# The gate product in three passes, and half of a convolution on GpSimd

**Profile.** How to read it: one execution, slowest core, us unless ns; L and a number is a source line. 1 busy time by engine, 2 the same in 40 slices (tenths; PEclk the granted TensorE clock), 3 DMA queues, 4 the chain that set the end, 5 groups by cost and what they waited for, 6 DMA issues and landing times.

```text
span 1835.2 us, 19886 instructions
## 1 busy us (share of the span) xinstructions
PE 1563.3 (85%) x7951; PEld 1111.5 (61%) x7951; DVE 1067.0 (58%) x1781; ACT 512.4 (28%) x684; POOL 523.0 (28%) x559
## 2 busy tenths in 40 slices
PE   4887689999996989998999889577777776987787
PEld 3866579988985789987977558442222222442234
DVE  1453566644547566545497647866766666675553
ACT  2340144433432244433331222022121211212111
POOL 2000000001000000001000003547777776777772
PEclk6898899999998899998999999879999998999999
DMA  9447655555755455554442145999999999999994
GB/s 350 160 138 276 242 215 177 180 195 209 306 184 207 149 207 184 183 190 172 138 138 97 68 150 210 417 357 417 418 418 418 418 418 376 418 416 419 418 419 182
DMA packets 115109, 488.86 MB, mean 266 GB/s; under 512 B 12152, under 2 KB 12288, under 8 KB 98512
## 3 DMA queue, kind: packets, MB, share of 16 engines
q0 software_dynamic: 77424, 284.26, 38.5%
q1 hardware_dynamic: 37600, 203.44, 31.0%
HBM read 486.59 MB, written 1.06 MB: 266 GB/s over the span
## 4 chain that ended last, share of the span: by engine, by line
PE 56%; DMA 14%; DVE 13%; POOL 11%; issue 5%; ACT 1%; SPq 0%; DVEq 0%; POOLq 0%; ACTq 0%
PE G L865 21%; PE G L875 20%; POOL late L494 5%; DMA ybuf<-in_peer_u,mod 5%; PE M L1328 4%; DMA late<-in_peer_v,mod 3%; POOL mod L494 3%; DMA ring<-in_wpack 2%; DMA mod<-in_peer_v,mod 2%; POOL arena L494 2%; PE G L1244 2%; PE T L865 2%; POOL ybuf L494 1%; PE G L920 1%; DVE mod L2052 1%
## 5 line engine op out<-in xcount | busy, mean ns | idle before, releaser
L1416 DVE TENSOR_TENSOR wlo<-ring,whi 128x2048 fp32r<-128x2048 f32 x116 | 265.8, 2292 | 287.3 <-ACT whi L516 287.2
L516 ACT ACTIVATE whi<-ring 128x2048 fp32r<-128x2048 f32 x120 | 229.3, 1911 | 327.9 <-PE G L875 171.8
L1328 PE MATMUL M<-late,cB 128*128 128x512 f32 x480 | 231.8, 612 | 45.6 <-DMA late<-in_peer_v,mod 45.6
L2052 DVE SCALAR_TENSOR_TENSOR late<-late,G 128x1024 f32<-128x1024 f32 x128 | 154.4, 1220 | 101.3 <-DMA late<-in_peer_u,mod 101.2
L1328 PEld LDWEIGHTS M<-late,cB 128*128 128x128 f32 x480 | 83.8, 189 | 191.0 <-DMA late<-in_peer_v,mod 121.1
L804 ACT ACTIVATE cB<-consts,mod 128x128 f32<-128x128 f32 x240 | 90.2, 398 | 351.9 <-PE M L1328 348.8
L1328 PE MATMUL M<-mod,cB 128*128 128x512 f32 x240 | 121.0, 633 | 39.5 <-DMA mod<-in_peer_v,mod 25.7
L494 POOL DMA_INDIRECT late<-in_peer_u,mod x128 | 122.1, 954 | 40.8 <-issue 34.8
L494 POOL DMA_INDIRECT late<-in_peer_v,mod x128 | 121.2, 947 | 39.4 <-issue 28.7
L1328 PEld LDWEIGHTS M<-mod,cB 128*128 128x128 f32 x240 | 43.2, 196 | 114.3 <-DMA mod<-in_peer_v,mod 63.7
L865 PE MATMUL G<-hTl,whi 128*128 128x256 f32 x760 | 108.3, 286 | 0.0
(11 more groups left out here) (378 smaller groups left out, 2546.4 us busy)
## 6 DMA issues: line engine op xcount, KB each, us to landing
ring<-in_wpack SPq DMA_DIRECT2D x192, 1024.0 KB, 5.2
mod<-in_ada_b POOLq DMA_DIRECT2D x4, 512.0 KB, 8.7
arena<-in_norm_g POOLq DMA_DIRECT2D x4, 512.0 KB, 7.5
late<-in_peer_u,mod POOLq DMA_INDIRECT x128, 8.4
late<-in_peer_v,mod POOLq DMA_INDIRECT x128, 8.3
xs<-in_x SPq DMA_DIRECT2D x1, 1024.0 KB, 13.0
arena<-in_wsT POOLq DMA_DIRECT2D x1, 1024.0 KB, 8.1
mod<-in_ln_g POOLq DMA_DIRECT2D x1, 1024.0 KB, 12.4
```

Source lines behind the costliest of these rows:

```text
L516: nc.scalar.activation(whi[:, q % 2, :], ring[:, raw % RING, :], ACT.Copy).then_inc(hi_done, 1)
L1328: ins = nc.tensor.matmul(M[:, nb, :], diags[:, k % DIAGS, :], rowbufs[g % GBUF][:, nb, :], start=(n == 0), stop=(n == NSEL - 1))
L1416: V.tensor_tensor(wlo[:, q % 2, :], ring[:, raw % RING, :], whi[:, q % 2, :].bitcast(F32), ALU.subtract).then_inc(raw_free[raw % RING], 1)
L2052: V.scalar_tensor_tensor(out=row, in0=row, scalar=1.0, in1=G[:, t, :, :], op0=ALU.mult, op1=ALU.mult, accum_out=dots[:, t, n:n + 1]).then_ ...
```

**Starting point.**

- median of 3 runs: 1839.92 us (1836.14 to 1845.18)
- profiled execution: 1837.45 us, span 1835.2 us
- TensorE matmul busy: 1563.3 us (85%)
- VectorE busy: 1067.0 us (58%)
- ScalarE busy: 512.4 us (28%)
- GpSimd busy: 523.0 us (28%)
- VectorE low part of a weight buffer (L1416), mean of 116: 2.29 us

**Task.**

```python
proj = h @ w_in[i]
q, k, v, qi, ki, wi, glu_in, gates = jnp.split(proj, _split_points(), axis=-1)
...
y_att = dsa_attention(q, k, v, qi, ki, wi, rel_bias) @ w_att_out[i]
y_conv = conformer_conv(glu_in, conv_w[i], conv_b[i], conv_ln_g[i], conv_ln_b[i], w_conv_out[i])
g = jax.nn.sigmoid(gates + b_gate[i]).reshape(B, S, N_BRANCH, D)
mixed = g[:, :, 0, :] * y_att + g[:, :, 1, :] * y_conv
x = x + mixed @ w_out[i]
```

**Change tried.** The gate product becomes one of the split ones (fp32r, three passes, 512 columns at a time). Its eight low parts are made by VectorE, its high parts by ScalarE. [...] VectorE keeps the lower two tiles, and its order of work is arranged anew.

```diff
 SPLIT = ("a_qk", "a_v", "a_o", "a_out", "up0", "down0", "b_u", "b_v", "b_out", "up1", "down1", "qi", "qkv", "glu",
-         "out")
+         "gates", "out")
-WIDE = ("a_v", "a_o", "a_out", "b_v", "qkv", "out")
+WIDE = ("a_v", "a_o", "a_out", "b_v", "qkv", "gates", "out")
...
+        tapbuf = carve(arena, 6912, (2, TOK))
...
             pool.wait_ge(sem("dots_done"), 3)
             load(clnb, A["conv_ln_b"].partition_broadcast(P), "l_cln")
+            pool.wait_ge(sem("l_small"), 80)
+            pool.wait_ge(sem("glu_done"), 1)
+            high = ycT[:, 2:4, :]
+            for w in range(TAPS):
+                if w:
+                    pool.wait_ge(sem("tap_high"), w)
+                dst = tapbuf if w else high
+                nc.gpsimd.tensor_tensor(dst, upad[:, 2:4, w:w + TOK], bcast(cwcol[:, 2:4, w], 2, TOK),
+                                        ALU.mult).then_inc(sem("tap_product"), 1)
+                pool.wait_ge(sem("tap_product"), w + 1)
+                nc.gpsimd.tensor_tensor(high, high, tapbuf if w else bcast(cbcol[:, 2:4], 2, TOK),
+                                        ALU.add).then_inc(sem("tap_high"), 1)
...
-            gate_sigmoid(0)
-            exponentials(0)
-            for nb in (1, 2):
+            split("gates", 0)
+            for nb in range(4):
+                if nb < 3:
+                    split("gates", nb + 1)
                 gate_sigmoid(nb)
-            exponentials(1)
-            gate_sigmoid(3)
+                if nb in (1, 2):
+                    exponentials(nb - 1)
...
+                for t in range(TT):
+                    nc.tensor.matmul(G[:, b % 2, t, :], ones[0:1, :], bgrow[0:1, 512 * nb:512 * nb + 512],
+                                     start=True, stop=False)
                 for half in range(2):
-                    h, c0 = 2 * (UNIT0["gates"] + nb) + half, 512 * nb + 256 * half
-                    w = raw(h)
-                    for t in range(TT):
-                        dst = G[:, b % 2, t, 256 * half:256 * (half + 1)]
-                        nc.tensor.matmul(dst, ones[0:1, :], bgrow[0:1, c0:c0 + 256], start=True, stop=False)
-                        ins = product(dst, lambda k: hT[:, k, t * P:(t + 1) * P], lambda k: w[:, k, :], False)
-                    ins.then_inc(raw_free[h % RING], 1)
+                    h = 2 * (UNIT0["gates"] + nb) + half
+                    pe.wait_ge(raw_free[h % RING], h // RING + 1)
+                    wide(b, SPLIT0["gates"] + 2 * nb + half, 4 * half, lambda t, k: hTh[:, k, t * P:(t + 1) * P],
+                         lambda t, k: hTl[:, k, t * P:(t + 1) * P], False, half == 1)
...
-            pe.wait_ge(sem("tap"), CH // P * TAPS)
+            pe.wait_ge(sem("tap"), 2 * TAPS)
+            pe.wait_ge(sem("tap_high"), TAPS)
...
+            split_one("gates", 0, 0)
             each_tile(lambda t, sc: V.scalar_tensor_tensor(out=sc, in0=sc, scalar=AH ** -0.5 * H ** -0.5,
...
             dve.wait_ge(sem("dve_step"), n_dve[0])
+            split_one("gates", 0, 1)
+            conv(12, 17)
+            split_one("gates", 1, 0)
             copies("qT", [q2T[:, 2 * g:2 * g + 2, :].rearrange("p c n -> p (c n)") for g in range(2)])
             copies("kT", [k2T[:, 2 * g:2 * g + 2, :].rearrange("p c n -> p (c n)") for g in range(2)])
...
-            conv(0, 12, TAPS)
-            conv(2, 0, 4)
+            split_one("gates", 1, 1)
+            conv(17, 22)
             spare_done("logit")
...
             softmax(0)
-            conv(2, 4, 9)
+            split("gates", 2)
             normalise(0)
-            conv(2, 9, 17)
+            conv(22, 25)
             probabilities(0)
...
             softmax(1)
-            conv(2, 17, 23)
+            split("gates", 3)
             normalise(1)
+            conv(25, TAPS)
             probabilities(1)
-            conv(2, 23, TAPS)
```

More of the change, by code:

```diff
@@ L1795, in add_head, with conv @@
                 return V.scalar_tensor_tensor(out=sc, in0=dot, scalar=wi[:, t, h:h + 1], in1=sc, op0=ALU.mult, op1=ALU.add)
-            def conv(c0, w0, w1):
+            def conv(w0, w1):
                 for w in range(w0, w1):
-                    for c in (c0, c0 + 1):
+                    for c in (0, 1):
                         src = upad[:, c, w:w + TOK]
@@ L1804, in conv @@
                         else:
-                            dve.wait_ge(sem("tap"), (c0 // 2) * 2 * TAPS + 2 * w + c - c0 - 1)
+                            dve.wait_ge(sem("tap"), 2 * w + c - 1)
                             ins = V.scalar_tensor_tensor(out=ycT[:, c, :], in0=src, scalar=cwcol[:, c, w:w + 1],
@@ L1826, in _ @@
                     dve.wait_ge(sem("glu_done"), 1)
-            conv(0, 0, 6)
+            conv(0, 6)
             split("qkv", 2)
@@ L1832, in _ @@
                 if a == 1:
-                    conv(0, 6, 12)
+                    conv(6, 12)
                 link(V.tensor_tensor(qsq, src, src, ALU.mult))
```

**Forecast.** TensorE and VectorE were taken as both nearly full, with the chain of waits through the gate products. 1840 + 3 (waits) + 41 (GpSimd exclusion), less a few for partial waits, gave 1878 us, range 1853 to 1903.

**Outcome.** The edit cost 2.8% of the run time.

The kernel after takes 1893.08 us (median of 8 runs, 1890.48 to 1894.88), beside 1840.82 us for the kernel before in the same job: ratio 1.0281, 95% interval 1.0261 to 1.0300. It is slower by about 52 us, within the range of the forecast and above its likeliest value.

A forecast was written before the change was run, and what follows sets the result against it.

The forecast's parts named there:

- 36 operations x 1.13 us = 41 us: From 930 us to the second product's last low part, about 36 two-SBUF-input VectorE operations each wait for one 1.13 us GpSimd step.
- The first half of the gate product waits until VectorE is at 950 us, the second until 963.: First gate product: its first low part comes near 950 us, its second near 963; the product ends near 970, before 960.
- TensorE's saving is spent on waits; the stretch ends about 3 us late.: Four gate products: about 15 us saved on TensorE goes into waits for VectorE's low parts; the stretch ends about 3 us late.
- 15 of saving: Four gate products on TensorE: 10.9 us each in three passes instead of 14.6, saving about 15 us.
- 3 of delay: End of the stretch: about 3 us late, after waits for low parts summed through the four gate products.
- Less a few for partial waits.: Deduction of a few us from the sum 1840 + 3 + 41, for VectorE operations that wait only partly for GpSimd.
- at least 70 were counted: GpSimd's 62 convolution steps of about 1.13 us each fill at least 70 us from about 930 us on.

**Why the prediction was right.**

**The main cause.** VectorE and GpSimd exclude each other where GpSimd reads operands from SBUF and VectorE reads two. GpSimd's 62 multiplies and adds held VectorE from 926 to 1022 us: a tap there took 1.28 us instead of 0.40, and VectorE's 60 taps of the stretch 56.3 us in all, beside 25.1 us where GpSimd only fills. With GpSimd doing one tap of 31, the other 30 left out of the computation and all else unchanged, the kernel took 1852.74 instead of 1893.08 us; with 120 fills by GpSimd behind that tap, which read nothing, 1857.15 us. So some 40 of the 52 us are this exclusion. With GpSimd's half of the convolution alone, and the gate product left as it was, the kernel took 1870.93 us, 1.3% over the kernel before. The Trainium skill, "SBUF — State Buffer", section "Who interferes with whom", states that a VectorE instruction with two SBUF inputs contends with a GpSimd instruction that reads SBUF and not with one that only writes it. Both halves agree with these runs (1.28 us a tap beside multiplies and adds, 0.41 beside fills). No run here parts GpSimd's reading from its arithmetic.

**The evidence for it stood in the kernel before.** There GpSimd made one low part in 4.51 us while VectorE had a subtraction that lasted 4.46 us instead of 0.68. That was enough to foresee the direction and the rough size of the change.

**"36 operations x 1.13 us = 41 us".** The forecast let every VectorE operation with two SBUF inputs between 930 us and the last low part of the second gate product wait for one GpSimd step. The total was right: taking GpSimd's taps out shortened the stretch by 37.8 us and VectorE's busy time by 42. The parts were not, and that they added up so well was in part luck. By the order of the kernel the 36 are 22 taps, six low parts, six operations of the norms and two masks of the scores; beside GpSimd they lost 29.7 us against the run with one tap on GpSimd, 0.82 us each and not 1.13. A slowed tap cost 0.88 us more: the two engines alternate at GpSimd's pace, and VectorE's 0.40 us is mostly hidden in it. A low part lost 0.1 to 1.1 us, an operation of the norms up to 1.1. Taps that the forecast had not counted made up for that: ten in front of these 36 lost 8.0 us, as GpSimd had begun at 926 us, and ten behind them 3.6.

**"The first half of the gate product waits until VectorE is at 950 us, the second until 963."** Right, with no contention: with the product split and all taps on VectorE, these low parts began 36.7 and 49.3 us behind the zero fill at the start of the stretch, which is 950 and 963 us in the times of the kernel before. The first gate product ended there at 973, where 970 was forecast. With contention the low parts stood at 977 and 991.

**"TensorE's saving is spent on waits; the stretch ends about 3 us late."** The step was right in direction and too small, and here lies what the forecast missed. With all taps on VectorE and the product split, the kernel took 1854.73 us, 0.48% over the kernel before; the forecast allowed 3 us, 0.16%. The stretch was 11.8 us longer. TensorE stood still in it for 22.8 us instead of 7.8, 15 us more, where the forecast's 15 of saving and 3 of delay make 18; but its busy time fell only from 122.29 to 119.10 us, 3.2 us where 15 were counted. The term left out is TensorE's clock. In the kernel before, TensorE was busy for 122.29 of the 130.10 us of this stretch, at a granted clock of 1.00, 2.4 GHz. With the waits for low parts the granted clock over the stretch was 0.84 to 0.86: it fell to 1.2 GHz, and the next matmuls ran at half the rate. The second half of the first gate product and then the other three, in the chain of waits of the run with one tap on GpSimd (start, us, what):

```profile
960.97 8.58 PE G L889 x24
...
973.94 12.71 PE G L889 x48
...
998.28 12.55 PE G L889 x48
...
1033.19 13.80 PE G L889 x48
```

At 0.227 us a matmul these would be 5.4 and three times 10.9 us. They lose 3.1, 1.8, 1.7 and 2.9 us to the clock, and the first half of the first product, in front of them, about as much as the second. In front of the last one the clock had fallen in the logits already, where two matmuls took 1.15 us instead of 0.63. TensorE is busy 125.21 us in that stretch, although the gate products alone were to need 15 us less than before. Its waits for low parts add 17.7 us, where there had been 1.2; the line of this run and then that of the kernel before:

```profile
PE G L889 <- DVE wlo L1431: 17.7, 5, 5.0
```

```profile
PE G L875 <- DVE wlo L1416: 1.2, 1, 1.2
```

So the saving of 15 us was work removed, and it was given back in two ways: in waits, and in matmuls at half the rate. That the waits made the clock fall is read from the order of events; no run held the clock up, and whether the split product would gain then was not tried. The clock is one of two reasons why the measured 1893 us lies above the likeliest 1878.

**"Less a few for partial waits."** The other reason: the 6 us taken off here, from 1884 to 1878, were not found. GpSimd's steps waited as well (1.10 us became 2.97 behind a low part), so its 62 steps lasted 96 us where at least 70 were counted, and VectorE had them beside it that much longer.

**The two costs do more than add up.** In the stretch, the split with all taps on VectorE cost 11.8 us, GpSimd's half alone 32.6, and both together 53.9, which is 9.5 us more than their sum. In the change the low parts that TensorE awaits stand in VectorE's slowed work: it waited 44.5 us for low parts and 7.7 for VectorE to copy the queries, against 19.4 and 0.4 with the split alone, and 12.4 and 14.4 with GpSimd's half alone. How much of the 9.5 us this accounts for was not measured.

**What to carry to other kernels.**

Before handing elementwise work to GpSimd, look at what VectorE does in the same stretch: where its operations read two tensors in SBUF, as here, the two engines take turns, and the slower sets the pace. Beside GpSimd steps of 1.1 to 1.3 us a VectorE tap lasted 1.28 us, three times the 0.40 us that it needs by itself. And a product that becomes cheaper on a full TensorE by waiting for another engine can pay for the clock as well: here products with 10.9 us of matmuls took 12.5 to 13.8 us behind such waits.

**What the runs showed of the hardware.**

- The exclusion is per instruction and mutual, yet not a plain sum. Back-to-back taps and GpSimd steps alternate one to one, at 1.28 us a pair. Undisturbed, beside the top-k, GpSimd's multiply took 1.04 us and its add 1.27 to 1.30, 1.16 in the mean; with a tap of 0.40 us that would be 1.56 in a row. So most of a tap overlaps a GpSimd step.
- It also took VectorE's multiply-add by scalars with one tensor in SBUF: two such operations on 128x256 took 2.06 us beside GpSimd's first multiply and 0.73 us in the kernel before. The Trainium skill, "SBUF — State Buffer", section "Who interferes with whom", counts `tensor_scalar` among those that can take the shared ports; the rows agree.
- Untouched beside GpSimd's adds were the top-k (replacement 0.27 us, 0.28 before), reductions (1.22 us both) and copies out of PSUM (0.69 us both): VectorE lost nothing in the 10 us of the top-k, and GpSimd's steps ran there at their shortest.
